# Up projection with the weights stationary: 128 tokens move instead of 256 columns of weights, and the hidden block is never turned

## The chip, the cores and the metric

The kernel runs on the 8 cores of one Trainium2 chip, one launch, each core on its own share of the tokens. The metric is the device time in microseconds of the slowest core. The times shown are medians over runs; the profile is one profiled execution, shown for the slowest of its cores.

## The reference, cut to what matters

One layer of an encoder: a mixer (neighbourhood attention and a gated linear recurrence, both fed by one input projection), its output projection with a residual, and then the part that the change is about, all in float32:

```python
h = h + jnp.einsum('bse,ed->bsd', mix, w_out[layer])
u = _rmsnorm(h, mlp_norm_w[layer])
a = jnp.square(jax.nn.relu(jnp.einsum('bsd,df->bsf', u, w_up[layer])))
h = h + jnp.einsum('bsf,fd->bsd', a, w_down[layer])
```

with `_rmsnorm(x, w) = x * rsqrt(mean(x*x) + 1e-6) * w`. There are 1024 tokens of width 1024, and the hidden width is 4096. Since the factor 1/rms of a token is positive, it may be left out ahead of the ReLU and applied after the square as 1/rms squared, up to the output of the down projection.

## The kernel before, in words

A core owns 128 tokens. Every product in float32 is made from three fp32r matmuls: each operand is split into a high part and the rest (hi and lo), and hi·hi, hi·lo and lo·hi are added up in PSUM. `product` (L1308) issues the three, from the lines L1310, L1311 and L1312. Weights come as panels of 1 MB (1024 rows by 256 columns) over SP's DMA queue into a few slots; ScalarE makes a panel's hi part (`panel_hi`, L652), VectorE its lo part in place (`split_lo`, L556). A slot is loaded again when the last unit that reads it is done.

The work stands as a list of units (`UNITS`), which TensorE walks in order; the other engines walk the same list with their own share of each unit. Tables set before which unit ScalarE (`HI_BEFORE`) and VectorE (`LO_BEFORE`, `LO_AMID`) split which panel. All waits are semaphore waits written by hand.

The stages: warm-up matmuls on zeros; the first four units, which take the first panels and the tokens in six pieces of their 1024 rows (`first_units`, L1448, one matmul of 512 columns each, L1453 to L1459); the other input projections with the recurrence and the attention between them (key units `k`, the output gate `hg`, value units `v`); the output projection in four units `wo`, each with its residual sum, a transpose of the summed block on TensorE (`turn_residual`, L1599) and the two parts of the transposed block `uT`, already times the norm's weights; then 16 up units and 16 down units, `up 0, up 1, up 2, dn 0, up 3, dn 1, ...`.

An up unit before holds 128 tokens of `uT` stationary and moves 256 columns of the panel: 8 slices of 128 rows by three matmuls, 24 in all. Its output has tokens on the partitions. ScalarE takes it through the ReLU with the scale 1/rms (L934) into `a_tok`, VectorE squares it (L1273), TensorE turns it with two transposes (`turn_hidden`, L1609), and ScalarE (L853) and VectorE (L1176) take the two parts `aT` out of PSUM. A down unit holds `aT` stationary and moves 512 columns, 12 matmuls, into two banks that gather all 16 units. At the end VectorE adds them to the residual in three parts (L1303).

Of the kernel before, what the change touches and what calls it, by code (L numbers as in the profile page):

```python
# [137 lines left out]
WARM_UP = 8  # L138
# [3 lines left out]
FIRST_PANELS = 2  # L142
ROW_TILES = (4, 5, 6, 8, 9, 10, 11, 12)
# [18 lines left out]
def split_order():  # L162
# [34 lines left out]
    for panel, within in ((("hg", 1), ("k", 7)), (("wo", 3), ("wo", 0)), (("up", 0), ("wo", 0)), (("up", 1), ("wo", 1)), (("up", 2), ("wo", 3))):  # L197
# [21 lines left out]
def hybrid_block(nc, w_first, panels, x_own, x_oth, x_win, x_rows, x_tok, consts, lev_masks, na_mask, na_bias, out):  # L219
    ctx = ExitStack()  # L220
    with ctx:
# [242 lines left out]
        a_sq_done, aT_done, aT_hi, aT_lo = sem("a_sq_done"), sem("aT_done"), sem("aT_hi"), sem("aT_lo")  # L464
# [46 lines left out]
        ORDER = (0, 1, B_OWN, *range(2, FIRST_PIECES), *range(B_2, len(X_BLOCKS)))  # L511
# [54 lines left out]
        def _(sp):  # L566
# [29 lines left out]
            for j in range(FIRST_PIECES):  # L596
                sp.dma_start(first_piece(wM_raw, j), first_piece(w_first, j)).then_inc(w0_load[j], 16)
                load_x(j)
                if j == 1:
                    load_x(B_OWN)  # L600
# [34 lines left out]
        def _(act):  # L635
# [18 lines left out]
            def tokens_hi(b):  # L654
# [5 lines left out]
                for k in range(X_BLOCKS[b][3][1] - k0):  # L660
                    if b < B_OWN and k0 + k:
                        act.activation(sq_major[:, k0 + k, :], x_part(b, 0)[:, k, :], ACT.Square).then_inc(x_sq_act, 1)
                    act.activation(x_part(b, 1)[:, k, :], x_part(b, 0)[:, k, :], ACT.Copy,
                                   scale=norm_w(k0 + k)).then_inc(x_hi_done, 1)
# [194 lines left out]
            for b in range(FIRST_PIECES):  # L859
# [3 lines left out]
                if b == 1:  # L863
                    tokens_hi(B_OWN)
# [12 lines left out]
            for u, (kind, i) in enumerate(UNITS):  # L877
# [37 lines left out]
                elif kind == "wo":  # L915
# [53 lines left out]
        def _(dve):  # L969
# [204 lines left out]
            def take_hidden(j):  # L1174
                dve.wait_ge(aT_hi, j + 1)
                dve.tensor_tensor(aT[:, j % 2, 1, :], bank[6 + j % 2][:, 0:256], aT[:, j % 2, 0, :].bitcast(F32),  # L1176
# [11 lines left out]
            for b in range(FIRST_PIECES):  # L1188
# [7 lines left out]
                if b == 1:  # L1196
# [13 lines left out]
            for u, (kind, i) in enumerate(UNITS):  # L1210
# [76 lines left out]
                for what, h in ATTENTION_AFTER.get(u, ()):  # L1287
                    if what == "mean":
# [504 lines left out]
```

## Time and profile before

| | |
|---|---|
| median of 2 runs | 342.52 us (342.39 to 342.64) |
| the profiled execution | 342.84 us |
| its span, slowest core (core 2) | 341.1 us |
| spans of the 8 cores | 339.6 to 341.1 us |
| mean granted TensorE clock | 0.994 to 1.000 of full speed |
| TensorE busy | 334.0 us, 98%, 2410 matmul records |
| weight loads busy | 305.8 us, 90%, 2410 records |
| VectorE busy | 250.7 us, 74% |
| ScalarE busy | 232.4 us, 68% |
| loaded from HBM | 72.57 MB |

A matmul of plain fp32 shows as two records, one of fp32r as one; each record has its own weight load. Records of successive matmuls overlap, since each lasts longer than the distance to the next start, so a busy share near 100% does not mean that the array has nothing to spare. For the cost of a matmul in a stream one reads the distance between starts. In rows by stretch the engines stand in the order TensorE, its weight loads, VectorE, ScalarE, GpSimd, and the clock is the granted share of full speed. Idle time in front of an instruction stands in brackets, with what ended it.

### The profile page before, as it was taken

Reading aid. Unit: us, or ns where it says so; the run is one execution under the profiler, and the core shown is the slowest. Engines: PE = TensorE matmul, PEld = TensorE weight load, DVE = VectorE, ACT = ScalarE, POOL = GpSimd, SP = SyncE. Lnnn points to the kernel's source line nnn. Section 1 sums busy time; section 2 is a strip of 40 time slices with the busy share of each in tenths; the row PEclk is TensorE's granted clock in tenths of the full one; section 3 lists DMA queues with packets and bytes.
Section 4 is the critical chain, followed back from the end, with each engine's and each line's share of the span. In section 5 each row is a group of like instructions: output and inputs, shape, how many; then the busy total and the mean of one; then the engine's idle time right before and its main releaser. Section 6 shows DMA issues by size and latency. Waiting matters only on the chain.

```text
span 341.1 us, 6006 instructions; the slowest of 8 cores (339.6 to 341.1 us)
## 1 busy us (share of the span) xinstructions
PE 334.0 (98%) x2410; PEld 305.8 (90%) x2410; DVE 250.7 (74%) x342; ACT 232.4 (68%) x354; POOL 0.2 (0%) x4
## 2 busy tenths in 40 slices
PE   8999999999999999999998999999999999999995
PEld 3788899999999999999897889999999898989984
DVE  4669977949960395898985767037789997887874
ACT  4977699989995958524265845275798767767760
POOL 0000000000000000000000000000000000000000
PEclk9999999999999999999997999999999999999999
DMA  7999915386447438312168106269999999999901
GB/s 200 271 286 343 372 67 184 140 233 224 178 139 256 147 139 300 110 20 106 37 213 261 54 17 219 92 203 321 335 332 351 328 347 340 345 340 331 335 41 62
DMA packets 14667, 73.48 MB, mean 215 GB/s; under 512 B 1648, under 2 KB 4208, under 8 KB 7344
## 3 DMA queue, kind: packets, MB, share of 16 engines
q1 hardware_dynamic: 12864, 71.30, 62.9%
q10 hardware_dynamic: 1776, 1.80, 1.9%
q8 instruction: 19, 0.31, 0.4%
q14 instruction: 8, 0.07, 0.1%
HBM read 72.57 MB, written 0.52 MB: 214 GB/s over the span
## 4 chain that ended last, share of the span: by engine, by line
PE 38%; DMA 6%; DVE 6%; issue 2%; ACT 1%; ACTq 0%; DVEq 0%
PE bank L1310 11%; PE bank L1312 11%; PE bank L1311 11%; DMA w_raw<-panels 6%; DVE w_lo L556 2%; PE bank L1580 2%; PE bank L1568 1%; PE wide L1609 1%; PE wide L1552 1%; DVE bias L1124 1%; DVE queries L1088 1%; DVE probs L1133 1%; DVE kT L1115 0%; PE wide L1590 0%; PE bank L1403 0%
## 5 line engine op out<-in xcount | busy, mean ns | idle before, releaser
L556 DVE TENSOR_TENSOR w_lo<-w_raw,w_hi 128x2048 fp32r<-128x2048 f32 x54 | 122.3, 2285 | 12.0 <-ACT w_hi L652 11.9
L652 ACT ACTIVATE w_hi<-w_raw 128x2048 fp32r<-128x2048 f32 x54 | 103.0, 1915 | 21.9 <-DMA w_raw<-panels 20.4
L1310 PE MATMUL bank<-w_hi,uT 128*128 128x256 f32 x128 | 36.3, 284 | 0.4 <-DVE uT L1171 0.4
L1310 PE MATMUL bank<-w_hi,xg_hi 128*128 128x256 f32 x128 | 36.7, 287 | 0.0
L1312 PE MATMUL bank<-w_hi,xg_lo 128*128 128x256 f32 x128 | 36.2, 283 | 0.0
L1311 PE MATMUL bank<-w_lo,xg_hi 128*128 128x256 f32 x128 | 36.2, 283 | 0.0
L1312 PE MATMUL bank<-w_hi,uT 128*128 128x256 f32 x128 | 36.0, 281 | 0.0
L1311 PE MATMUL bank<-w_lo,uT 128*128 128x256 f32 x128 | 36.0, 281 | 0.0
L1310 PE MATMUL bank<-w_hi,aT 128*128 128x512 f32 x64 | 26.5, 413 | 0.4 <-issue 0.4
L1310 PE MATMUL bank<-w_hi,xw_hi 128*128 128x256 f32 (+1 forms) x80 | 23.9, 299 | 1.5 <-DVE w_lo L556 1.5
L1312 PE MATMUL bank<-w_hi,aT 128*128 128x512 f32 x64 | 25.2, 394 | 0.0
L1310 PEld LDWEIGHTS bank<-w_hi,uT 128*128 128x128 f32 x128 | 24.1, 188 | 1.2 <-DVE uT L1171 0.7
L1311 PE MATMUL bank<-w_lo,aT 128*128 128x512 f32 x64 | 25.0, 391 | 0.0
L1311 PEld LDWEIGHTS bank<-w_lo,uT 128*128 128x128 f32 x128 | 24.1, 188 | 0.6
L1311 PEld LDWEIGHTS bank<-w_lo,xg_hi 128*128 128x128 f32 x128 | 24.6, 192 | 0.0
L1312 PEld LDWEIGHTS bank<-w_hi,xg_lo 128*128 128x128 f32 x128 | 24.5, 192 | 0.0
L1310 PEld LDWEIGHTS bank<-w_hi,xg_hi 128*128 128x128 f32 x128 | 24.5, 192 | 0.0
L1312 PEld LDWEIGHTS bank<-w_hi,uT 128*128 128x128 f32 x128 | 24.1, 188 | 0.0
L1310 PE MATMUL bank<-w_hi,xo_hi 128*128 128x256 f32 x80 | 23.5, 293 | 0.0
L1312 PE MATMUL bank<-w_hi,xw_lo 128*128 128x256 f32 (+1 forms) x80 | 23.3, 291 | 0.0
L1311 PE MATMUL bank<-w_lo,xw_hi 128*128 128x256 f32 (+1 forms) x80 | 23.2, 290 | 0.0
L1311 PE MATMUL bank<-w_lo,xo_hi 128*128 128x256 f32 x80 | 22.6, 283 | 0.0
(226 smaller groups left out, 814.6 us busy)
## 6 DMA issues: line engine op xcount, KB each, us to landing
w_raw<-panels SPq DMA_DIRECT2D x54, 1024.0 KB, 15.6
rows_in<-x_rows SPq DMA_DIRECT2D x7, 512.0 KB, 9.6
xw_raw<-x_win SPq DMA_DIRECT2D x2, 1152.0 KB, 5.8
bias<-na_bias ACTq DMA_DIRECT2D x6, 288.0 KB, 3.5
xg_raw<-x_oth SPq DMA_DIRECT2D x3, 512.0 KB, 12.6
wM_raw<-w_first SPq DMA_DIRECT2D x4, 256.0 KB, 7.1
xg_raw<-x_oth SPq DMA_DIRECT2D x4, 256.0 KB, 7.8
wM_raw<-w_first SPq DMA_DIRECT2D x2, 512.0 KB, 10.6
```

The source lines that it names most:

```text
L556: dve.tensor_tensor(w_lo[SLOT[n]][:, :], w_raw[SLOT[n]][:, :], w_hi[HI_SLOT[n]][:, :].bitcast(F32), ALU.subtract).then_inc(done, 1)
L652: act.activation(w_hi[HI_SLOT[n]][:, :], w_raw[SLOT[n]][:, :], ACT.Copy).then_inc(w_hi_done, 1)
L1088: dve.tensor_tensor(q, q, query_factor(n), ALU.mult).then_inc(lev_moved, 1)
L1124: step(dve.scalar_tensor_tensor(bias[:, half, :, :], hidden, BIG, bias[:, half, :, :], ALU.mult, ALU.subtract))
L1133: ins = dve.tensor_tensor_reduce(probs[:, h % 4, KHALF * half:KHALF * half + KHALF], wide[:, x, 0:KHALF], bias[:, half, x, :], 1.0, 3e38, ...
L1310: pe.matmul(dst, a[0], b[0], start=first, stop=False)
L1311: pe.matmul(dst, a[0], b[1], start=False, stop=False)
L1312: return pe.matmul(dst, a[1], b[0], start=False, stop=last)
L1552: ins = pe.matmul(wide[:, x, 0:KHALF], q_pairs[rows, p, :], kT[rows, p, KHALF * half:KHALF * half + KHALF], start=True, stop=True)
L1568: ins = pe.transpose(dst, probs[:, h % 4, a:a + n], ident)
L1580: ins = pe.matmul(values_bank(p // 2)[64 * x:64 * x + 64, P * (p % 2):P * (p % 2) + P], v_win[0:n, t, 64 * h:64 * h + 64], pT[0:n, h, t, : ...
L1609: ins = pe.transpose(bank[6 + j % 2][:, P * x:P * x + P], a_tok[:, j % 2, P * x:P * x + P], ident)
```

## The change

In an up unit the panel's 128 by 128 blocks are now stationary and the 128 tokens of `uT` move (`up_share`): for each of 8 slices two halves of 128 hidden columns, and for each the three matmuls hi·hi, hi·lo, lo·hi, 48 matmuls in all. The output has hidden columns on the partitions, which is what the down unit needs, so the two transposes a unit are gone. The ReLU has no scale; ScalarE and VectorE take the two parts `aT` from `a_tok`. The factor is made as 1/rms squared and applied at the output, with the residual sum. In the first up unit the first two slices of the second one run between slices 5 and 6.

With it come edits elsewhere: six warm-up matmuls instead of eight; the core's own tokens loaded, split and used behind the fourth piece instead of the second; in the first pieces the copy of the hi part ahead of the square, and matmuls ordered by operand for all four pieces of one slice; VectorE's split of the first value panel one step earlier; the last down panel's split one unit earlier.

```diff
-WARM_UP = 8
+WARM_UP = 6
...
+OWN_BEHIND = 3
...
-                          (("hv", 1), ("hv", 3)), (("k", 1), ("k", 0)), (("hg", 0), ("k", 5)), (("v", 0), ("hg", 1)), (("v", 1), ("v", 1)),
-                          (("wo", 0), ("v", 3)), (("dn", 15), ("dn", 14))):
+                          (("hv", 1), ("hv", 3)), (("k", 1), ("k", 0)), (("hg", 0), ("k", 5)), (("v", 1), ("v", 1)),
+                          (("wo", 0), ("v", 3)), (("dn", 15), ("dn", 13))):
...
-    for panel, within in ((("hg", 1), ("k", 7)), (("wo", 3), ("wo", 0)), (("up", 0), ("wo", 0)), (("up", 1), ("wo", 1)), (("up", 2), ("wo", 3))):
+    for panel, within in ((("hg", 1), ("k", 7)), (("v", 0), ("hg", 0)), (("wo", 3), ("wo", 0)), (("up", 0), ("wo", 0)), (("up", 1), ("wo", 1)), (("up", 2), ("wo", 3))):
...
-        ORDER = (0, 1, B_OWN, *range(2, FIRST_PIECES), *range(B_2, len(X_BLOCKS)))
+        ORDER = (*range(OWN_BEHIND + 1), B_OWN, *range(OWN_BEHIND + 1, FIRST_PIECES), *range(B_2, len(X_BLOCKS)))
...
             def take_hidden(j):
-                act.wait_ge(aT_done, j + 1)
+                act.wait_ge(a_sq_done, j + 1)
...
-                act.activation(aT[:, j % 2, 0, :], bank[6 + j % 2][:, 0:256], ACT.Copy).then_inc(aT_hi, 1)
+                act.activation(aT[:, j % 2, 0, :], a_tok[:, j % 2, :], ACT.Copy).then_inc(aT_hi, 1)
...
-                        inverse_root(h_rs[:, 0:1], h_ssq[:, 0:1], h_rs_done, scale=1.0 / D)
-                        act.wait_ge(h_rs_done, 1)
+                        step(act.activation(h_rs[:, 0:1], h_ssq[:, 0:1], ACT.Ln, scale=1.0 / D, bias=eps_col[:, 0:1]))
+                        act.activation(h_rs[:, 0:1], h_rs[:, 0:1], ACT.Exp, scale=-1.0).then_inc(h_rs_done, 1)
                 elif kind == "up":
                     act.wait_ge(proj_done, u + 1)
                     if i >= 2:
-                        act.wait_ge(aT_done, i - 1)
-                    act.activation(a_tok[:, i % 2, :], unit_bank(u)[:, 0:256], ACT.Relu, scale=h_rs[:, 0:1]).then_inc(act_freed, 1)
+                        act.wait_ge(aT_lo, i - 1)
+                    act.activation(a_tok[:, i % 2, :], unit_bank(u)[:, 0:256], ACT.Relu).then_inc(act_freed, 1)
...
+                        if u == UNIT[("hg", 0)]:
+                            split_lo(dve, LO_AMID[u][0], w_lo_dve)
                         qk_result(UNIT[("k", h)])
...
-                dve.tensor_tensor(h_tok[:, c0:c1], h_tok[:, c0:c1], bank[4 + c0 // 512][:, c0 % 512:c0 % 512 + c1 - c0],
-                                  ALU.add).then_inc(out_ready, 1)
+                dve.scalar_tensor_tensor(h_tok[:, c0:c1], bank[4 + c0 // 512][:, c0 % 512:c0 % 512 + c1 - c0], h_rs[:, 0:1],
+                                         h_tok[:, c0:c1], ALU.mult, ALU.add).then_inc(out_ready, 1)
...
                 elif kind == "up":
-                    for k in range(KT):
-                        if (i, k) == (0, 4):
-                            turn_residual(3)
-                        pe.wait_ge(uT_lo, k + 1)
-                        ins = product(b[:, 0:PC], [uT[:, x, k, :] for x in range(2)], panel(n, k, 0, PC), k == 0, k == KT - 1)
+                    if i == 0:
+                        up_share(u, 0, 4)
+                        turn_residual(3)
+                        up_share(u, 4, 6)
+                        pe.wait_ge(*freed(BEFORE_IN_BANK[u + 1]))
+                        wait_panel(pe, n + 1)
+                        up_share(u + 1, 0, 2)
+                    ins = up_share(u, (6, 2)[i] if i < 2 else 0, KT)
...
+            def up_share(u, k0, k1):
+
+                for k in range(k0, k1):
+                    pe.wait_ge(uT_lo, k + 1)
+                    for f in range(2):
+                        w = panel(panel_of(u), k, P * f, P * f + P)
+                        dst = unit_bank(u)[:, P * f:P * f + P]
+                        for x, y in ((0, 0), (0, 1), (1, 0)):
+                            ins = pe.matmul(dst, w[x], uT[:, y, k, :], start=(k, f, x, y) == (0, 0, 0, 0),
+                                            stop=(k, x) == (KT - 1, 1), skip_group_check=True)
+                return ins
...
-                if kind == "up" and i:
-                    turn_hidden(i - 1)
-                if (kind, i) == ("dn", FFB - 3):
-                    turn_hidden(FFB - 1)
```

Where an up unit ends and a down unit begins, TensorE's order before is this (the name behind the comma is the stationary operand; the numbers are those of the buffers):

```order
L1310 MATMUL bank<-w_hi_145,uT 128x256
L1311 MATMUL bank<-w_lo_157,uT 128x256
L1312 MATMUL bank<-w_hi_145,uT 128x256
L1609 MATMUL wide<-cst,a_tok 128x128 x2
L1310 MATMUL bank<-w_hi_144,aT 128x512
L1311 MATMUL bank<-w_lo_149,aT 128x512
L1312 MATMUL bank<-w_hi_144,aT 128x512
```

and at such a place of the changed kernel (one half of 128 hidden columns is two rows):

```order
L1503 MATMUL bank<-uT,w_hi_146 128x128 x2
L1503 MATMUL bank<-uT,w_lo_152 128x128
L1314 MATMUL bank<-w_hi_147,aT 128x512
L1315 MATMUL bank<-w_lo_150,aT 128x512
L1316 MATMUL bank<-w_hi_147,aT 128x512
```

The operands of the up matmuls have changed places, each has 128 columns where it had 256, and the transposes between the two units are gone.

On VectorE, around the first output gate unit `hg 0`, the split of the first value panel (`w_lo_151`) stands before behind the last key result (`kT`):

```order
L1133 ISA probs,half_min<-wide,bias 128x288
L1133 ISA half_min 128x1
L1115 SCALAR_TENSOR_TENSOR kT<-qk_raw_121,cst,qk_sq_118 128x288
L556 TENSOR_TENSOR w_lo_151<-w_raw_135,w_hi_144 128x2048
L1143 COPY pT<-bank 64x128
L1124 SCALAR_TENSOR_TENSOR bias<-key_mask,bias 128x576
```

and in the changed kernel ahead of it:

```order
L1134 ISA probs,half_min<-wide,bias 128x288
L1134 ISA half_min 128x1
L557 TENSOR_TENSOR w_lo_151<-w_raw_135,w_hi_144 128x2048
L1116 SCALAR_TENSOR_TENSOR kT<-qk_raw_121,cst,qk_sq_118 128x288
L1144 COPY pT<-bank 64x128
L1125 SCALAR_TENSOR_TENSOR bias<-key_mask,bias 128x576
```

The split has moved past the one instruction that waits for ScalarE there.

## Rows read from the trace of the kernel before

**Rows 1.** By stretch: its us; busy us (instructions) of each engine; clock, DMA share, GB/s.
```profile
242.00:270.00 28.00, 27.55 (x197) 25.77 (x196) 24.70 (x25) 23.36 (x29) 0.00 (x0) 1.00 1.00 341
270.00:300.00 30.00, 30.00 (x195) 27.28 (x194) 27.03 (x22) 21.46 (x21) 0.00 (x0) 1.00 0.99 344
```

**Rows 2.** Timeline, TensorE, one up and one down unit: start us, length us, instruction.
```profile
289.95 0.28 PE L1310 MATMUL bank<-w_hi,uT 128*128 128x256 f32 x1
...
292.66 0.28 PE L1312 MATMUL bank<-w_hi,uT 128*128 128x256 f32 x1
...
292.78 0.38 PE L1609 MATMUL wide<-cst,a_tok 128*128 128x128 f32 x2
...
292.92 0.47 PE L1310 MATMUL bank<-w_hi,aT 128*128 128x512 f32 x1
...
293.23 0.39 PE L1311 MATMUL bank<-w_lo,aT 128*128 128x512 f32 x1
...
295.75 0.28 PE L1310 MATMUL bank<-w_hi,uT 128*128 128x256 f32 x1
```

**Rows 3.** Timeline, two chains of short matmuls; then the second's stretch, columns of Rows 1.
```profile
38.55 0.86 PEld L1326 LDWEIGHTS wide<-cst,rs_oth 128*128 128x128 f32 x7 [0.24 <-issue]
39.33 0.30 PEld L1326 LDWEIGHTS wide<-cst,rs_own 128*128 128x128 f32 x2
39.55 0.19 PEld L1310 LDWEIGHTS bank<-w_hi,xg_hi 128*128 128x128 f32 x1
...
38.55 0.95 PE L1326 MATMUL wide<-cst,rs_oth 128*128 128x2 f32 x8
...
116.41 5.52 PE L1505 MATMUL wide<-h_v,keys 128*128 128x128 f32 x48
121.76 1.06 PE L1505 MATMUL bank<-h_v,keys 128*128 128x128 f32 x8
122.58 0.37 PE L1310 MATMUL bank<-w_hi,xo_hi 128*128 128x256 f32 x1
...
116.40:122.50 6.10, 6.10 (x57) 6.10 (x56) 4.19 (x4) 6.10 (x8) 0.00 (x0) 1.00 0.64 242
```

**Rows 4.** Weight loads by shape (second shape: the load): count, busy us, mean ns.
```profile
L1311 PEld LDWEIGHTS bank<-w_lo,uT 128*128 128x128 f32 x128 | 24.1, 188 | 0.6
...
L1505 PEld LDWEIGHTS wide<-h_v,keys 128*128 128x128 f32 x48 | 5.4, 192 | 0.0
...
L1310 PEld LDWEIGHTS bank<-w_hi,xw_hi 128*64 128x64 f32 x16 | 2.2, 135 | 0.4 <-issue 0.4
```

**Rows 5.** Timeline, the start: warm-up, first operand, first matmul.
```profile
6.13 0.72 ACT L663 ACTIVATE xg_hi<-xg_raw,cst 128x512 fp32r<-128x512 f32 x1 [1.41 <-DMA xg_raw<-x_oth]
...
9.16 0.19 PEld L1615 LDWEIGHTS wide<-warm 128*128 128x128 f32 x1 [0.24 <-issue]
9.59 0.19 PEld L1615 LDWEIGHTS wide<-warm 128*128 128x128 f32 x1 [0.24 <-issue]
...
10.05 1.49 PE L1453 MATMUL bank<-xg_hi,wM_hi 128*128 128x512 f32 x4
```

**Rows 6.** Timeline around the first value unit; then its stretch, columns of Rows 1.
```profile
179.79 0.52 DVE L1115 SCALAR_TENSOR_TENSOR kT<-qk_raw,cst,qk_sq 128x288 f32<-128x288 f32 x1 [1.47 <-ACT qk_sq L668]
180.23 2.29 DVE L556 TENSOR_TENSOR w_lo<-w_raw,w_hi 128x2048 fp32r<-128x2048 f32 x1
...
182.77 0.36 PE L1310 MATMUL bank<-w_hi,xw_hi 128*128 128x256 f32 x1 [1.49 <-DVE w_lo L556]
...
186.49 0.28 PE L1310 MATMUL bank<-w_hi,xw_hi 128*128 128x256 f32 x1
...
182.60:187.30 4.70, 4.53 (x25) 4.57 (x26) 1.78 (x7) 2.59 (x5) 0.00 (x0) 0.64 0.84 263
```

**Rows 7.** Timeline, TensorE's waits in the first up and the last down unit.
```profile
245.12 0.39 PE L1310 MATMUL bank<-w_hi,uT 128*128 128x256 f32 x1 [0.45 <-DVE uT L1171]
...
334.93 0.47 PE L1310 MATMUL bank<-w_hi,aT 128*128 128x512 f32 x1 [0.41 <-issue]
```

More of the change, by code:

```diff
@@ L598, in _ @@
                 load_x(j)
-                if j == 1:
+                if j == OWN_BEHIND:
                     load_x(B_OWN)
@@ L1349, in unit @@
                 n = panel_of(u)
-                if BEFORE_IN_BANK.get(u) is not None and (kind, i) != ("wo", 1):
+                if BEFORE_IN_BANK.get(u) is not None and (kind, i) not in (("wo", 1), ("up", 1)):
                     pe.wait_ge(*freed(BEFORE_IN_BANK[u]))
-                if n and u == FIRST_UNIT[n] and (kind, i) != ("wo", 1):
+                if n and u == FIRST_UNIT[n] and (kind, i) not in (("wo", 1), ("up", 1)):
                     wait_panel(pe, n)
@@ L1448, in first_units @@
             def first_units():
-                pe.wait_ge(w_hi_done, 1)
-                pe.wait_ge(x_hi_done, 1)
-                for h in range(HG):
-                    pe.matmul(unit_bank(h)[:, :], wM_hi[:, 0, P * h:P * h + P], xg_hi[0][:, 0, :], start=True, stop=False)
-                pe.wait_ge(w_lo_dve, 1)
-                for h in range(HG):
-                    pe.matmul(unit_bank(h)[:, :], wM_lo[:, 0, P * h:P * h + P], xg_hi[0][:, 0, :], start=False, stop=False)
-                pe.wait_ge(x_lo_done, 1)
@@ L1458, in first_units @@
-                for h in range(HG):
-                    pe.matmul(unit_bank(h)[:, :], wM_hi[:, 0, P * h:P * h + P], xg_lo[0][:, 0, :], start=False, stop=False)
-                for piece in range(1, FIRST_PIECES):
-                    pe.wait_ge(w_hi_done, piece + 1)
-                    pe.wait_ge(w_lo_dve, piece + 1)
+                for piece in range(FIRST_PIECES):
                     ks = range(PIECE_ENDS[piece], PIECE_ENDS[piece + 1])
-                    for k in ks:
-                        pe.wait_ge(x_lo_done, before_block(piece) + k - ks[0] + 1)
+                    if len(ks) == 1:
+                        k = ks[0]
+                        pe.wait_ge(w_hi_done, piece + 1)
+                        pe.wait_ge(x_hi_done, before_block(piece) + 1)
@@ L1466, in first_units @@
                         for h in range(HG):
-                            ins = product(unit_bank(h)[:, :], major_panel(k, P * h, P * h + P), [xg_hi[0][:, k, :], xg_lo[0][:, k, :]],
-                                          False, k == KT - 1)
-                            if k == KT - 1:
-                                ins.then_inc(proj_done, 1)
-                    for k in range(0 if piece == 1 else ks[0], ks[-1] + 1):
+                            pe.matmul(unit_bank(h)[:, :], wM_hi[:, k, P * h:P * h + P], xg_hi[0][:, k, :], start=k == 0, stop=False)
@@ new lines, in first_units @@
+                        pe.wait_ge(w_lo_dve, piece + 1)
+                        for h in range(HG):
+                            pe.matmul(unit_bank(h)[:, :], wM_lo[:, k, P * h:P * h + P], xg_hi[0][:, k, :], start=False, stop=False)
+                        pe.wait_ge(x_lo_done, before_block(piece) + 1)
+                        for h in range(HG):
+                            pe.matmul(unit_bank(h)[:, :], wM_hi[:, k, P * h:P * h + P], xg_lo[0][:, k, :], start=False, stop=False)
+                    else:
+                        pe.wait_ge(w_hi_done, piece + 1)
+                        pe.wait_ge(w_lo_dve, piece + 1)
+                        for k in ks:
+                            pe.wait_ge(x_lo_done, before_block(piece) + k - ks[0] + 1)
+                            for h in range(HG):
+                                ins = product(unit_bank(h)[:, :], major_panel(k, P * h, P * h + P), [xg_hi[0][:, k, :], xg_lo[0][:, k, :]],
+                                              False, k == KT - 1)
+                                if k == KT - 1:
+                                    ins.then_inc(proj_done, 1)
@@ L1472, in first_units @@
+                    for k in range(0 if piece == OWN_BEHIND else ks[0], ks[-1] + 1) if piece >= OWN_BEHIND else ():
                         pe.wait_ge(x_lo_done, before_block(B_OWN) + k + 1)
@@ L1600, in turn_residual @@
                 ins.then_inc(uT_done, 1)
-            def turn_hidden(j):
-                pe.wait_ge(a_sq_done, j + 1)
-                if j >= 2:
-                    pe.wait_ge(aT_lo, j - 1)
-                else:
-                    pe.wait_ge(uT_lo, 2 * (3 + j))
-                for x in range(2):
-                    ins = pe.transpose(bank[6 + j % 2][:, P * x:P * x + P], a_tok[:, j % 2, P * x:P * x + P], ident)
-                ins.then_inc(aT_done, 1)
             pe.wait_ge(warm_ready, 1)
```

13 lines of the change are left out of this document (7 added, 6 removed).

## The prediction, made before the changed kernel was run

> **What bounds the kernel now.** I read the busy time by stage first [rows 1]. From 242 to 300 us, in the feed-forward part, TensorE is busy nearly all the time at the full clock, VectorE is idle some 3 us of each stretch, and the DMA engines stand at a share of about 1.00. So a matmul that is added there costs its own time, as long as the panels keep coming. A busy time of TensorE adds up overlapping matmuls, so I take costs from starts, not from durations. One pair of units, up and down, runs from 289.95 to 295.75: 5.80 us [rows 2]. The 24 up matmuls of 256 columns start at 289.95 and the transposes behind them at 292.78: 2.83/24 = 0.118 us each. Down matmuls of 512 columns start every 0.23, eleven of them from 293.23 to 295.75. So in this stage time follows the moving columns: 0.118 for 256, 0.23 for 512.
>
> **The up projection (the main term).** The change splits each of the 384 matmuls of 256 moving columns into two of 128, so 768, and each still loads 128 columns of weights. By columns alone that would cost nothing. But the loads double, from 384 to 768, and a load has a price of its own. The trace has one place where nothing else counts: five statistics matmuls (ten records) with two moving columns [rows 3]. Their weight loads start at 38.55, then at 39.33 seven loads later, and the next line's load starts at 39.55: 9 loads in 1.00 us, 0.111 each, with almost nothing streaming. A chain of matmuls with 128 columns both loaded and moving gives the same from another side: 56 records from 116.41 to 122.58, 0.110 each.
>
> Those are plain fp32; are the loads of the up projection, in fp32r, alike? In duration, yes [rows 4]: 188 ns for fp32r against 192 ns, and a load of 64 columns takes 135. So a load grows by (188-135)/64 = 0.83 ns a column, 0.106 us for 128. At 256 moving columns this hides behind the matmul (0.118); at 128 it does not. I take 0.111 us for each of the 768, the nearest row. The ends: 0.106 (the slope) and 0.120 (the stage's own 0.118 shows that its matmuls run a little over their columns, and may keep doing so). That is 768 x 0.111 = 85.2 against 384 x 0.118 = 45.3: **+39.9 us** (+36.1 to +46.9).
>
> The Trainium skill (TensorE: Matmul & The Clock Gate, section "Weight-path perf modes — Fast Weight Load (FWL) and DoubleRow") speaks against a part of this: a load of 128 weights of a type other than FP32 gets a fast mode, measured there at about twice the speed. If fp32r counted as such a type, an estimate from that page would be 0.056 us a load, and the up projection would cost no more than now. The trace disagrees: the fp32r load of 188 ns is as long as the fp32 load of 192.
>
> **The transposes of the hidden block.** Sixteen pairs on TensorE go. From the last up matmul (292.66) to the second down matmul (293.23) are 0.57 us, of which 0.118 and 0.23 are those matmuls: 0.22 a pair [rows 2], **-3.5 us**. The copies that took the turned block out of PSUM stay, one on ScalarE and one on VectorE a unit, now from SBUF. I cost that at nothing: VectorE is not the bound with 24.70 busy of 28 us now [rows 1], and a pair of units will last 2.3 us longer.
>
> **The square root.** The factor 1/rms leaves the ReLU and becomes one factor at the output, in the same three final VectorE operations. Nothing comes or goes on the path; the wait of ScalarE for it ends long before.
>
> **Side edits.** (a) Two of eight warm-up matmuls go. A warm-up matmul is two records of 0.43 us, and the first real matmul starts only at 10.05, though its operands are written by 6.85 [rows 5]. That gives 4 x 0.43 = **-1.7 us**. The own tokens move behind the fourth piece, their DMA too: half a MB less lies ahead of pieces three and four on SP's queue, but ScalarE's square and copies and VectorE's differences of the own tokens now stand ahead of the fifth piece's. If the fifth piece is late for that, TensorE waits there and a part of the 1.7 goes; I count half as the low end. (b) The VectorE split of the first value panel is put ahead of the last key result. Now TensorE idles 1.49 us for it, until 182.77; then the clock stands for a while at its lower level (1.2 GHz; the stretch has a mean of 0.64 of full speed): 18 matmuls from 182.77 to 186.49 take 3.72 us where 18 x 0.120 = 2.16 would do [rows 6]. VectorE has 1.47 us idle right where the split goes, and the key result that it pushes back is not needed for several units. I take both losses as gone: **-3.0 us**. (c) The second up unit's first slices run in the wait for the last residual slices, 0.45 us, and the last down panel is split one unit earlier, 0.41 us [rows 7]: **-0.9 us**.
>
> **Sum.** The profiled execution took 342.84 us (span 341.1; the median of the two runs shown is 342.52, 0.1% less). 342.84 + 39.9 - 3.5 - 1.7 - 3.0 - 0.9 = 373.6. I forecast **374 us**. Its own range is 370 (loads at 0.106) to 383 (0.120, and half of the side gains of a and b lost further down): slower by 8 to 12%.
>
> **Rivals.**
>
> *The loads stay hidden* (not slower). If a matmul of 128 columns needs only its columns, 0.059 us, the up projection costs 45.3 as now and the gains are left. But then the panels bound: at 344 GB/s [rows 1] two panels of 1.05 MB take 6.10 us, more than the 5.58 that a pair would need, so the transposes' 3.5 is not paid out, only what comes earlier or at the end: 342.84 - 1.7 - 3.0 - 0.9 = 337.2 (333.7 if the loads keep up). It decides as soon as a load takes under 0.06 us. For it: in [rows 2] nothing shows a load as a cost. Against it: the 0.111 with two columns. Between this and my case lie all prices from 0.059 to 0.111. Chance 0.12.
>
> The Trainium skill (same page, section "Back-to-back issue gap") gives about 81 ns for a sustained stream of a load and a matmul of 128 columns; an estimate from it is 62.2 us for the up projection and about 351 us in all, and no stream of this width and type is in the trace.
>
> *A narrow fp32r matmul runs as plain fp32 does.* A plain fp32 matmul of 128 columns is two records of 0.111, so 0.222. No fp32r matmul in the trace moves fewer than 256 columns, so nothing there excludes it. 768 x 0.222 = 170.5 instead of 85.2: 459 us. Against it: at 256 and 512 columns fp32r follows its columns with no fixed part that would show such a step. Chance 0.08.
>
> *The clock falls in the new stage.* It stood at the lower level once in the trace behind a wait [rows 6], and there a matmul started every 0.207. If the up units ran so, 768 x 0.207 = 159.0: 447 us; less if it falls only in part. Against it: the 56 records of 128 columns in [rows 3] ran at the full level. Chance 0.06.
>
> **Chances and range.** My forecast has 0.74. With the loads hidden it makes 0.86 between 334 and 383, and the two rivals above 440 stay out. What this measurement can tell from no change is about 2%, so 335.7 to 349.4 us. Faster: 0.05 (the lower part of the first rival, and luck with the side edits); within: 0.09; slower: 0.86.
>
> **What would show it.** Right: weight loads in the up units still near 188 ns and starting every 0.11 us, an up unit of 5.3 us, no transposes behind it, DMA share under 1 in the stage, TensorE still without waits. Load starts every 0.06 with waits for panels would show the first rival, 0.22 at the full clock the second, a granted clock under 1 the third. A main term off by more than 7 us would be a load's price that is neither 0.106 nor 0.120; a first matmul at 8.3 us and no idle time before the first value unit would confirm (a) and (b).

## The result: 392.07 us, where 374 us was forecast

The changed kernel takes 392.07 us in the median (391.15 to 392.44, 11 runs), the kernel before, measured beside it, 342.44 us (342.02 to 342.82, 10 runs): a ratio of 1.145 (1.143 to 1.146). Slower was forecast, by 31 us; it became 50.

In every one of the changed kernel's 14 executions there, the profiled one included, one to three pairs of cores ran for part of the time at a lower granted clock, and the slowest core sets the time; in two later comparisons, each on a chip of its own, in the executions in which all cores kept the full clock, the same kernel took 374.31 to 375.69 and 373.42 to 374.04 us, with ratios to the kernel before of 1.090 (1.086 to 1.094) and 1.087 (1.086 to 1.089).

So there are two questions: whether the 31 us are what the forecast said they were, and where the other 18 come from. The list of cores of the profiled execution (391.62 us) separates them: span and mean granted clock of each core.

```profile
core 0: 389.8 us, clock 0.923
core 1: 388.9 us, clock 0.923
core 2: 371.6 us, clock 1.000
...
core 7: 370.9 us, clock 0.999
```

Six cores end 18 us before the other two. Add the 1.74 us that lie outside the span before (342.84 less 341.1), and core 2 stands for 373.3 us; the sum of the forecast was 373.6.

**Where cores 0 and 1 lose 18 us.** The page's line of clock by slice (core 0), then the execution cut in three stretches, first core 0, then core 2 over the same work (us; busy us and count of instructions of TensorE, its weight loads, VectorE, ScalarE, GpSimd; clock; DMA share; GB/s):

```profile
PEclk9988888888888888889999999999999999999999
```

```profile
0.00:16.40 16.40, 14.95 (x43) 9.22 (x44) 7.04 (x15) 9.26 (x15) 0.20 (x4) 1.00 0.85 232
16.50:175.60 159.10, 159.10 (x1073) 153.52 (x1072) 106.91 (x153) 109.99 (x195) 0.00 (x0) 0.81 0.52 175
175.80:389.00 213.20, 210.86 (x1644) 195.22 (x1642) 137.05 (x175) 111.30 (x146) 0.00 (x0) 1.00 0.58 196
```

```profile
0.00:16.40 16.40, 14.95 (x45) 9.40 (x46) 7.07 (x16) 9.29 (x16) 0.20 (x4) 1.00 0.87 241
16.50:157.40 140.90, 140.90 (x1075) 135.95 (x1074) 106.72 (x153) 109.71 (x194) 0.00 (x0) 1.00 0.65 196
157.50:371.00 213.50, 210.71 (x1640) 194.88 (x1639) 136.97 (x175) 110.91 (x146) 0.00 (x0) 1.00 0.65 196
```

The same thousand matmuls, with the same splits beside them, take 159.1 us on core 0 and 140.9 on core 2: 18.2 us. After them the cores need 213.2 and 213.5 us. It was no wait: TensorE is busy in both stretches from end to end, and over the whole span of core 0 it has one wait only, the one for the zeros of the warm-up (us in total, times, longest), as on core 2. What differs is the clock, 0.81 of full speed against 1.00; the lower share of the DMA engines (0.52 against 0.65) goes with the longer time. In core 0's timeline matmuls of 256 columns start every 0.133 us (0.40 for three), where core 2 takes 0.120. Core 0's wait, and a piece of its timeline:

```profile
PE wide L1627 <- DVE warm L1180: 1.5, 1, 1.5
```

```profile
53.84 0.30 PE L1314 MATMUL bank<-xg_hi,w_hi 128*128 128x256 f32 x1
53.97 0.30 PE L1315 MATMUL bank<-xg_lo,w_hi 128*128 128x256 f32 x1
54.11 0.30 PE L1316 MATMUL bank<-xg_hi,w_lo 128*128 128x256 f32 x1
54.24 0.30 PE L1314 MATMUL bank<-xg_hi,w_hi 128*128 128x256 f32 x1
```

And the stretch ends at 175.6 us, while the up projection begins only at 256 us on core 0: it could bring the fall, if at all, only from one execution to the next.

**The stage that was forecast** (core 2, answering to [rows 1, 2, 4]): two stretches, the start and end of an up unit and of its down unit, and the loads of the high weights over all 16 units (shortest, median, longest in ns).

```profile
242.00:270.00 28.00, 28.00 (x228) 26.98 (x227) 20.64 (x17) 17.38 (x17) 0.00 (x0) 1.00 1.00 329
270.00:300.00 30.00, 30.00 (x220) 27.96 (x220) 20.18 (x16) 17.20 (x16) 0.00 (x0) 1.00 0.88 262
```

```profile
289.39 0.34 PE L1503 MATMUL bank<-uT,w_hi 128*128 128x128 f32 x2
...
294.58 0.27 PE L1503 MATMUL bank<-uT,w_lo 128*128 128x128 f32 x1
294.70 0.45 PE L1314 MATMUL bank<-w_hi,aT 128*128 128x512 f32 x1
...
297.51 0.33 PE L1503 MATMUL bank<-uT,w_hi 128*128 128x128 f32 x2
```

```profile
L1503 PEld LDWEIGHTS bank<-uT,w_hi x512: 187/192/192, 237.7 to 359.4; 128*128 128x128 f32 x171
```

From 289.39 to 294.70 are 5.31 us for 48 matmuls: 0.111 each, at the full clock. A pair of units lasts 8.12 us where it lasted 5.80 in [rows 2]. That pair before was a short one: the first up matmuls of twelve pairs in a row stand at these places, first in the kernel before, then in the changed one.

```profile
254.91 0.28 PE L1310 MATMUL bank<-w_hi,uT 128*128 128x256 f32 x1
...
324.92 0.28 PE L1310 MATMUL bank<-w_hi,uT 128*128 128x256 f32 x1
```

```profile
256.90 0.34 PE L1503 MATMUL bank<-uT,w_hi 128*128 128x128 f32 x2
...
354.38 0.33 PE L1503 MATMUL bank<-uT,w_hi 128*128 128x128 f32 x2
```

That is 70.01/12 = 5.83 us a pair before and 97.48/12 = 8.12 after, 2.29 more. The share of the DMA engines falls to 0.88, VectorE from 27.03 to 20.18 us of 30 [rows 1]: what had stood close beside TensorE stands clear of it. TensorE's only wait on this core is the one for the warm-up's zeros, and the first value unit follows the scores without idling (the 256-column matmuls 0.12 apart from the second on, unlike [rows 6]):

```profile
PE wide L1627 <- DVE warm L1180: 1.4, 1, 1.4
```

```profile
179.09 0.76 PE L1574 MATMUL wide<-kT,q_pairs 64*128 64x288 f32 x4
179.78 0.39 PE L1314 MATMUL bank<-w_hi,xw_hi 128*128 128x256 f32 x1
180.00 0.28 PE L1315 MATMUL bank<-w_lo,xw_hi 128*128 128x256 f32 x1
180.12 0.28 PE L1316 MATMUL bank<-w_hi,xw_lo 128*128 128x256 f32 x1
```

### The profile page after: what moved, and what is told of

It reads as the page before. It is cut to its first block, busy times and chain, and to the rows that moved or that the text cites. A ratio compares the mean times of both kernels' runs of the same rounds, so it can differ in the third digit from the quotient of the medians.

```text
span 389.8 us, 6687 instructions; the slowest of 8 cores (370.6 to 389.8 us)
## 1 busy us (share of the span) xinstructions
PE 385.2 (99%) x2758; PEld 358.2 (92%) x2758; DVE 251.2 (64%) x342; ACT 230.8 (59%) x354; POOL 0.2 (0%) x4
## 4 chain that ended last, share of the span: by engine, by line
PE 99%; DVE 0%; DVEq 0%; issue 0%
PE bank L1503 22%; PE bank L1314 20%; PE bank L1316 19%; PE bank L1315 19%; PE wide L1627 2%; PE bank L1550 2%; PE wide L1527 2%; PE bank L1562 1%; PE bank L1602 1%; PE wide L1574 1%; PE bank L1590 1%; PE bank L1470 1%; PE bank L1467 1%; PE bank L1464 1%; PE bank L1514 1%; PE bank L1399 1%
## 5 line engine op out<-in xcount | busy, mean ns | idle before, releaser
L1503 PE MATMUL bank<-uT,w_hi 128*128 128x128 f32 x512 | 85.9, 274 | 0.0
L1503 PEld LDWEIGHTS bank<-uT,w_hi 128*128 128x128 f32 x512 | 78.7, 192 | 1.1
L1503 PE MATMUL bank<-uT,w_lo 128*128 128x128 f32 x256 | 70.4, 275 | 0.0
L1503 PEld LDWEIGHTS bank<-uT,w_lo 128*128 128x128 f32 x256 | 49.1, 192 | 0.0
L935 ACT ACTIVATE a_tok<-bank 128x256 f32<-128x256 f32 x16 | 6.1, 384 | 54.7 <-PE bank L1503 54.7
L1274 DVE TENSOR_TENSOR a_tok<-a_tok 128x256 f32<-128x256 f32 x16 | 6.8, 426 | 43.0 <-ACT a_tok L935 43.0
L1314 PEld LDWEIGHTS bank<-w_hi,xg_hi 128*128 128x128 f32 x128 | 28.2, 220 | 0.0
L1315 PEld LDWEIGHTS bank<-w_lo,xg_hi 128*128 128x128 f32 x128 | 28.2, 220 | 0.0
L1316 PEld LDWEIGHTS bank<-w_hi,xg_lo 128*128 128x128 f32 x128 | 28.2, 220 | 0.0
L1316 PE MATMUL bank<-w_hi,xo_lo 128*128 128x256 f32 x80 | 24.0, 300 | 0.0
```

The costliest lines, as they stand in the source:

```text
L1274: dve.tensor_tensor(a, a, a, ALU.mult).then_inc(a_sq_done, 1)
L1314: pe.matmul(dst, a[0], b[0], start=first, stop=False)
L1315: pe.matmul(dst, a[0], b[1], start=False, stop=False)
L1316: return pe.matmul(dst, a[1], b[0], start=False, stop=last)
L1503: ins = pe.matmul(dst, w[x], uT[:, y, k, :], start=(k, f, x, y) == (0, 0, 0, 0), stop=(k, x) == (KT - 1, 1), skip_group_check=True)
```

## The experiments

Two things were to be shown: that the load sets the price of an up matmul, and what brings the lower clock. "Falls" below means that a pair of cores runs at 0.81 as above. Times of cores are of those at the full clock, as medians over the runs of one comparison, unless said otherwise.

### The price of a load

**Half the moving columns (e4).** The loads are whole, half the tokens' columns are left out of the up output; the start is that of the kernel before.

```diff
-                        dst = unit_bank(u)[:, P * f:P * f + P]
+                        dst = unit_bank(u)[:, P * f:P * f + P // 2]
...
-                            ins = pe.matmul(dst, w[x], uT[:, y, k, :], start=...
+                            ins = pe.matmul(dst, w[x], uT[:, y, k, 0:P // 2], start=...
```

> As e1_start_back, but each of the 768 up matmuls moves only 64 of the 128 tokens and still loads 128 by 128 weights; the other half of the up projection's output is left out. If the weight loads set the price (0.111 us each): an up unit stays at 5.3 us and an undisturbed core near 373 us. If the moving columns set it: an up unit falls to about 2.7 us and the core to about 331 us or the loads' bound near 337.

Measured: 438.8 and 422.06 us, slower than with all columns; no core was undisturbed, so the expected 373 us of such a core can't be read. The list of cores, then core 0: two stretches (columns as above; the clock is the third number from the end), and a piece of its timeline at each clock:

```profile
core 0: 417.9 us, clock 0.886
...
core 7: 420.1 us, clock 0.882
```

```profile
244.00:271.00 27.00, 27.00 (x117) 26.03 (x118) 11.61 (x10) 12.96 (x13) 0.00 (x0) 0.50 0.68 232
...
281.00:288.00 7.00, 7.00 (x57) 6.70 (x55) 3.50 (x2) 2.21 (x2) 0.00 (x0) 0.98 0.81 287
```

```profile
261.92 0.61 PE L1500 MATMUL bank<-uT,w_hi 128*128 128x64 f32 x2
262.35 0.40 PE L1500 MATMUL bank<-uT,w_lo 128*128 128x64 f32 x1
262.56 0.61 PE L1500 MATMUL bank<-uT,w_hi 128*128 128x64 f32 x2
...
282.97 0.39 PE L1500 MATMUL bank<-uT,w_hi 128*128 128x64 f32 x2
283.19 0.28 PE L1500 MATMUL bank<-uT,w_lo 128*128 128x64 f32 x1
283.31 0.39 PE L1500 MATMUL bank<-uT,w_hi 128*128 128x64 f32 x2
```

At the full clock three matmuls take 283.31 - 282.97 = 0.34 us, 0.113 each, with half the columns as with all: the columns are not the price. At 261.92 us they take 0.64, 0.213 each. There the granted clock is at its lower level of 1.2 GHz, 0.50 of full speed from 244 to 271 us, though TensorE is busy all the time and waits for nothing after the first pieces; later the clock goes to and fro between the two levels, on all eight cores. That is the third rival of the prediction: with 64 moving columns it set in, with 128 in no profiled execution. What brings it with 64 is not shown.

**Half the weight columns (h3).** Each load brings 64 columns, 128 tokens move; half the hidden values are left out.

```diff
-                        w = panel(panel_of(u), k, P * f, P * f + P)
-                        dst = unit_bank(u)[:, P * f:P * f + P]
+                        w = panel(panel_of(u), k, P * f, P * f + P // 2)
+                        dst = unit_bank(u)[0:P // 2, P * f:P * f + P]
```

> The changed kernel with half the stationary columns in the up projection: each load brings 64 columns in place of 128, the same 128 tokens move, and the other half of the hidden values is left out. Theory (the load sets the price of an up matmul, 0.111 us): the start-to-start time falls to 0.053 to 0.065 us, what 128 moving columns took in the kernel before, an up unit from 5.31 to 2.6 to 3.1 us, and the cores at full clock reach 327 to 336 us of span if the transfers behind the down units then allow it. Rival (a fixed price for each load, whatever its columns, or for each matmul): 0.10 us or more and an up unit over 4.8 us stay. Where the clock falls in the up stage, the matmuls at full clock alone are read.

Measured: 339.32 us, spans 334.0 to 337.5. Core 2's timeline, its loads over all units, and TensorE's longest wait (us in total, times, longest):

```profile
273.82 0.22 PE L1503 MATMUL bank<-uT,w_lo 128*64 128x128 f32 x1
273.88 0.28 PE L1503 MATMUL bank<-uT,w_hi 128*64 128x128 f32 x2
274.00 0.22 PE L1503 MATMUL bank<-uT,w_lo 128*64 128x128 f32 x1
```

```profile
L1503 PEld LDWEIGHTS bank<-uT,w_hi x512: 133/136/140, 237.5 to 324.6; 128*64 128x64 f32 x171
```

```profile
PE bank L1314 <- DVE aT L1177: 3.8, 7, 1.1
```

Three matmuls in 0.18 us, 0.060 each: halving the load halves the price, and 128 moving columns cost no more than that. Now TensorE waits for VectorE's `aT`, 3.8 us. Behind this wait stand the panels: the chain that ended last runs, in the up and down units, for 43.3 us over their transfers,

```profile
270.18 20.56 DMA w_raw<-panels
...
299.79 22.73 DMA w_raw<-panels
```

and from 242 to 300 us the DMA engines have a share of 1.00 and 0.99 at 327 and 331 GB/s. So the panels are the next bound, as the first rival of the prediction had it.

**One load saved in three (h5).** The high weights stay for the tokens' high and low part; the two halves of the result are not added.

```diff
-                        dst = unit_bank(u)[:, P * f:P * f + P]
-                        for x, y in ((0, 0), (0, 1), (1, 0)):
-                            ins = pe.matmul(dst, w[x], uT[:, y, k, :], ...
+                        dst = unit_bank(u)[:, 2 * P * f:2 * P * f + 2 * P]
+                        pe.matmul(dst, w[0], uT[:, :, k, :], start=(k, f) == (0, 0), stop=False, ...)
+                        ins = pe.matmul(dst[:, 0:P], w[1], uT[:, 0, k, :], start=False, ...)
```

> The changed kernel with one load saved in three in the up projection: the high part of the weights is loaded once and 256 columns move over it (the high and the low part of the tokens), the low part is loaded once for 128 columns; the two halves of the result are not added, so part of the hidden values is left out. Theory (a full load costs 0.111 us when less than that moves over it): 16 x (0.118 + 0.111) = 3.7 us for an up unit in place of 5.31, and 16 x 1.65 = 26 us less than the changed kernel's cores at full clock, so 345 us of span. Rival (the price is of the matmul instruction or of the columns, not of the load): with two instructions in place of three for the same columns, 0.16 us for each of the larger ones, an up unit of 4.3 to 4.9 us and 356 us or more.

Measured: 347.3 us, spans 343.2 to 345.5. Core 2:

```profile
283.82 0.22 PE L1503 MATMUL bank<-uT,w_lo 128*128 128x128 f32 x1
283.87 0.33 PE L1502 MATMUL bank<-uT,w_hi 128*128 128x256 f32 x1
284.05 0.22 PE L1503 MATMUL bank<-uT,w_lo 128*128 128x128 f32 x1
284.10 0.34 PE L1502 MATMUL bank<-uT,w_hi 128*128 128x256 f32 x1
```

Two loads and 384 columns from 283.87 to 284.10: 0.23 us, against 0.33 for the three loads over the same columns. The matmuls start in unequal steps (0.05 and 0.18), but the loads themselves in even ones, at 283.82, 283.93 and 284.05; so it is the loads, 0.11 to 0.12 each, that set the pace. The prices that were expected hold in their sum, 345 us of span.

### The edits outside the up projection

**All of them but the up projection (f1, and j4 again), and without the new start (f2).**

```diff
-WARM_UP = 8
+WARM_UP = 6
...
-                          (("wo", 0), ("v", 3)), (("dn", 15), ("dn", 14))):
+                          (("wo", 0), ("v", 3)), (("dn", 15), ("dn", 13))):
```

f1 and j4 have all of the change's edits outside the up stage (the diff shows two of them); f2 has only the table of splits as changed, and the split ahead of the key result.

> The changed kernel with the up projection, the transposes of its output and the scaling turned back to the form before: the new start, the split of the value panel's low part and the earlier panel 15 of the down weights stay. Theory (the up units' weight loads cost 39.9 us, the rest of the change gains): the cores at full clock run 5 to 7 us under the kernel before, so about 337 us, and 36 us under the changed kernel's cores at full clock (373). Rival (the edits outside the up stage lost time or gained nothing): 342 us at full clock. On the clock, theory S (the new start, with its matmuls a microsecond earlier and denser, sets off the fall to 0.8125 between 15 and 175 us): pairs of cores fall here in nearly every run, 337 + 18 = 355 us, while the kernel before on the same chip keeps 1.00 and stays at 342.5. Theory C (the fall belongs to the chip or the moment, not to the kernel): this kernel and the kernel before fall about equally often, both by 17 to 19 us when they do, or neither does.

> The kernel before with two edits alone: the low part of value panel 0 split ahead of the key mean, and panel 15 of the down weights taken one unit earlier. The start is that of the kernel before. Theory: the wait of 1.49 us at 181 us and the 1.56 us of low clock behind it go, so 339.5 us with the clock at 1.00. Rival: the split moves to a place where something else is late (the key mean's result behind it), and 342 us stay. On the clock, theory S (the new start sets the fall off): this kernel falls no more often than the kernel before. Theory C (chip or moment): the three kernels of this call fall about equally often.

> The kernel f1 unaltered: all edits of the change but the up projection, the new start among them. Cores at full clock 334.5 to 336.5 us. If the new start by itself raises the number of falls: more than the kernel before in the same rounds and clearly more than j1. If not: as many as the kernel before.

Measured, cores at full clock: before 339.7, f2 337.6, f1 335.4 us of span, all on one chip. So the value split and the earlier down panel gain 2.1 us, the start 2.2. j4, on another chip, is 339.35 us in the median, a ratio of 0.987 (0.986 to 0.988): in executions without a fall the side edits by themselves make the kernel 1.3% faster than before, less than the 2% that would count as a change here.

**The start turned back (e1), alone on the kernel before (e2), and eight warm-ups only (e3).** e3 is the changed kernel with the first pair of lines, e1 with both and the old order of matmuls and splits in the first pieces; e2 is the kernel before with the new start.

```diff
-WARM_UP = 6
+WARM_UP = 8
...
-OWN_BEHIND = 3
+OWN_BEHIND = 1
```

> The changed kernel with the whole start as it was before: eight warm-up matmuls, own tokens behind the second piece, square ahead of the hi copy, the old order of the first matmuls. Theory S (the new start brings pairs of cores to a granted clock of 0.8125 from 16 us on for 159 us, which costs 18 us): all eight cores at a mean clock above 0.99, slowest span 373 us, time 373.3 + 1.7 = 375 us. Rival U (the up units with their doubled weight loads do it, in the execution before, and the clock falls at the start of the next): two or more cores at 0.92 as now, spans up to 391, time 394 us.

> The kernel before with the new start alone; up units as before, with tokens stationary. Theory S: in every run at least one pair of cores at a mean clock near 0.91 (159 us at 0.8125), slowest time 341 + 18 = 359 us, undisturbed cores 1.7 us faster than before (span 339.3). Rival U: no core under 0.99, time 340.8 us.

> The changed kernel with eight warm-up matmuls instead of six, own tokens and the order of the first matmuls as in the change. If the two missing warm-up matmuls (the first real matmul at 8.3 us instead of 10.05) are what brings the lower clock: all cores above 0.99 and 375 us. If it is the new order of the first pieces: pairs of cores at 0.92 and 393 us. Rival U: 393 us too.

Measured, cores at full clock: e1 373.4, e3 372.8, e2 338.0 and the kernel before beside them 340.4 us; the changed kernel 371.2 (on two other chips). Eight warm-ups instead of six cost 1.6, the rest of the old start 0.6. On the clock these three could not decide: with the old start (e1) no fall was expected if the new one brings it, but here even the kernel before fell, in 6 of 7.

### The fall of the clock

Chips differ, so each comparison is read by itself. h1 and i3 are the changed kernel unaltered, h2 is e1 again. h4 and i1 are f2, and i2 is e1, with six matmuls of 256 zero columns among the first real ones, behind the 4th, 8th, 12th, 18th, 36th and 51st (the diff shows the first):

```diff
+            def ease():
+                pe.matmul(bank[7][:, 0:256], warm[:, 0:P], warm[:, 0:256], start=True, stop=True)
...
                     pe.matmul(unit_bank(h)[:, :], wM_hi[:, 0, P * h:P * h + P], xg_hi[0][:, 0, :], start=True, stop=False)
+                ease()
```

j1 is f1 with six of them, one behind each of the first six groups of four real matmuls; j3 is f2 with the first three; j2 is f2 with `WARM_UP = 11`, which begins the real work 2.6 us later, about what six zero matmuls take, and thins nothing.

> The changed kernel, unaltered, on the same chip and in the same rounds as the three below. Cores at full clock: 371 to 372 us of span. Theory S (its new start sets off the fall of the clock to 0.8125 from about 15 to 175 us on pairs of cores): at least nine runs in ten have a fallen pair, 392 us. Theory C (chip or moment): it falls as often as the kernel with the old start beside it and as the kernel before.

> The changed kernel with its whole start turned back to the form before (the same edit as e1). Cores at full clock 372.5 to 374 us. Theory S: falls no more often than the kernel before on this chip, so its runs without a fall, near 375.5 us, are at least a third as common as those of the kernel before. Theory C: as often as the changed kernel beside it. A third reading (U: the slower up stage itself, through what one execution leaves to the next): it falls far more often than the kernel before, old start or not.

> The kernel before with the value split and the earlier down panel (as f2), and with a matmul of 256 zero columns behind each group of four real ones in the first twelve such groups' place (six in all), which thins the real work while the first pieces come in. Cores at full clock: f2's 337 to 338 plus 6 x 0.43 us at most, 337 to 341 us of span. Theory S in its wider form (a steep rise of real matmul work in the first 15 us sets the fall off): falls clearly less often than the kernel before in the same rounds. Theory C: as often as the kernel before.

> The kernel h4 unaltered (the value split, the earlier down panel, and six matmuls of zero columns among the first real ones) on what may be another chip. Cores at full clock 339 to 342 us. Wider theory S (how steeply real matmul work rises in the first 15 us decides whether pairs of cores fall to 0.8125): fewer falls than the kernel before in the same rounds, at most half as many where that one falls in half its runs or more. Theory C: as many.

> The changed kernel with the start of the kernel before and the six matmuls of zero columns: its up projection is the changed one. Cores at full clock 372 to 376 us. Wider theory S: falls in fewer than a third of its runs while the changed kernel beside it falls in most, so about 376 us where that one takes 392. Theory C: as often as the changed kernel. Theory U (the heavier up stage brings the fall): as often as the changed kernel, and more than i1.

> The changed kernel unaltered, in the same rounds as i2. Theory S: a fallen pair of cores in most runs, more than in i2 and in the kernel before, 392 us. Theory C: the same share of runs as those two.

> All edits of the change but the up projection (as f1, with the new start), and six matmuls of 256 zero columns, one behind each group of four real matmuls of the first two slices. Cores at full clock: f1's 334.5 to 336 plus 2.5, 337 to 339 us of span, 340 in all. Theory S (the steepness of the real work in the first 15 us): no falls or next to none, so 340 us against 343 to 361 for the kernel before, faster than it in either state. Theory D (only the hour at which the real work begins counts): this one begins as early as f1 and falls as often as j4 beside it.

> The kernel f2 with eleven warm-up matmuls in place of eight: the real work begins 3 x 0.86 = 2.6 us later and is then as dense as before, so it spends the time of the eased start without thinning the real work. Cores at full clock 339 to 341 us of span. Theory S (the thinning counts): falls about as often as the kernel before. Theory D (the delay counts, or the longer stretch of zero matmuls ahead): as rarely as i1, no falls or next to none.

> The kernel f2 with three matmuls of zero columns instead of h4's six, all among the first twelve real matmuls. Cores at full clock 338.3 to 339.5 us of span (1.3 more than f2). Theory S: fewer falls than the kernel before, if three are enough; if as many as before, the later three matter.

Measured: executions with a fall, of all, by comparison (with the few of other forms, which stand below).

| comparison | kernel before | new start | old start, other edits | eased or later start |
|---|---|---|---|---|
| the result | 0 of 10 | changed 14 of 14 | | |
| second | 6 of 7 | e2 6 of 6, e3 (eight warm-ups) 6 of 6 | e1 5 of 6 | |
| third | 7 of 14 | f1 6 of 7 | f2 5 of 11 | |
| fourth | 6 of 17 | h1 4 of 7 | h2 1 of 5 | h4 1 of 12 |
| fifth | 9 of 17 | i3 2 of 6 | | i1 0 of 12, i2 0 of 4 |
| sixth | 1 of 20 | j4 1 of 5 | | j1 0 of 6, j2 0 of 12, j3 1 of 9 |

In the five kernels with a profiled fall (the changed one, e1, e2, e3, f2) it looks the same. Here e2, the kernel before with another start: its fallen pair, and the stretch on core 2, again 0.81 for 160 us and over as many matmuls:

```profile
core 2: 357.0 us, clock 0.916
core 3: 356.5 us, clock 0.914
```

```profile
14.30:174.70 160.40, 160.40 (x1074) 154.47 (x1074) 106.99 (x152) 111.45 (x196) 0.00 (x0) 0.81 0.56 180
```

What follows:

- *The up projection is not needed for the fall and did not raise its share.* The kernel before falls too, and the profiled falls are over before the up units begin. On the same chips the changed up projection with the old start (e1, h2) fell in 6 of 11, the kernel before in 12 of 24; i2 has it and fell in none of 4. In the comparison of the result neither part of the change was run alone.
- *The chip or the moment has a large say.* The unaltered kernel before goes from 0 of 10 to 6 of 7.
- *The start very likely has a say.* In the fifth comparison the eased start fell in none of 16 executions, with either up projection, where the kernel before fell in 9 of 17; if i1 and the kernel before were equally likely to fall, and each execution for itself, none of 12 beside 9 of 17 would come out about once in 400 times. h4 points the same way, less clearly (1 of 12 beside 6 of 17); f2, the same kernel without the zeros, had fallen in 5 of 11 beside 7 of 14 on another chip. The price is 2.6 us (340.2 against f2's 337.6 at full clock, on different chips), or 2.8 on one chip (j1's 339.0 against j4's 336.2). In i1's timeline below a group of four real matmuls and a zero one lasts 12.84 - 11.48 = 1.36 us where four at 0.23 are 0.92: 0.44 each, six of them 2.6.
- *Whether the new start by itself raises the odds stays open.* In five of six comparisons kernels with it (uneased) fell in a larger share than the kernel before, in the fifth in a smaller one. The first, 14 of 14 against 0 of 10, is the one clear case, and there the new start and the new up projection came together.
- *Whether thinner work or its later beginning helps stays open.* j1 and j2 did not fall, but on that chip the kernel before hardly did.

The eased start (i1, core 2):

```profile
11.24 0.59 PE L1451 MATMUL wide<-warm 128*128 128x256 f32 x2
11.48 1.28 PE L1462 MATMUL bank<-xg_hi,wM_lo 128*128 128x512 f32 x4
12.60 0.59 PE L1451 MATMUL wide<-warm 128*128 128x256 f32 x2
12.84 1.28 PE L1466 MATMUL bank<-xg_lo,wM_hi 128*128 128x512 f32 x4
```

The two falls of h4 and j3 (386.24 and 384.85 us) were of another, rarer form, all four cores of a die at mean clocks of 0.81 to 0.85, seen also once in e2, f1, h1 and i3; easing does not exclude it. Four more executions, two of them of the kernel before, had pairs at mean clocks of neither form (0.86 to 0.91, 0.93 to 0.98).

In executions without a fall the ratios to the kernel before were 0.993 for f2, 1.001 and 1.000 for h4 and i1, 0.999 for j2, 0.996 for j3, and, with the changed up projection, 1.097 for h2 and 1.101 for i2. So what easing costs is what f2 gains. j1 keeps a part of the side edits' gain: 342.03 us, 0.995 of the kernel before (0.994 to 0.997), without a fall in 6 executions; that it is safe from one is not shown, as the kernel before fell in only 1 of 20 beside it. None is faster than the kernel before by 2%.

## Why the prediction was wrong, step by step

- **The clock (the step that failed).** The sum was made against an execution whose cores had 0.994 to 1.000 of full speed, and took that for the changed kernel too, in every stage but one: the only rival on the clock placed a fall in the up units, at the lower level of [rows 6], with 447 us and a chance of 0.06. The clock fell elsewhere (16.5 to 175.6 us), to another value (0.81), with TensorE busy before and in it, and cost 18.2 us. No term, rival or end of the range held that; 383 is 9 us too low. What sets the fall off stays open.

  The Trainium skill (TensorE: Matmul & The Clock Gate, section "Seeing it yourself") tells of a peak-current limiter that takes a whole die to 13/16 of the clock once a third core of it starts dense matmuls, holds it there while the load lasts, and is not tripped by all-zero operands. The value agrees with the trace's 0.81. The rest agrees only in part: here pairs of cores fell, and whole dies rarely; the clock was back at 1.00 after 159 us, with TensorE as busy as before; and with all eight cores at work the kernel before went without a fall in 10 of 10 and in 19 of 20 executions. It was a rival to be weighed, and the prediction did not have it.
- **The price of a load: held.** 0.111 was taken and 0.111 measured; e4, h3 and h5 show that it is the load's. The Trainium skill's 81 ns (same page, section "Back-to-back issue gap") does not hold for these operands (0.111 us), and the fast load of its section "Weight-path perf modes — Fast Weight Load (FWL) and DoubleRow" does not appear: 192 ns here, where the plain fp32 loads of [rows 4] have 192.
- **Up projection and transposes together:** forecast 36.4 us (39.9 less 3.5), measured 16 x 2.29 = 36.6.
- **Warm-ups and start (a):** forecast -1.7, measured -2.2. The own tokens behind the fourth piece cost nothing; the halving for the low end was not needed.
- **Value split (b) and the last down panel:** forecast -3.0 and -0.41, measured -2.1. The waits of 1.49 and 0.41 went. The 1.56 us of low clock were over-counted: in the profiled execution two cores of eight had that dip (mean clock 0.994), and without it the slowest core is only the next one, 340.6 us instead of 341.1. This miss and that of (a) go opposite ways, which is luck, and part of why 373.3 us on core 2 lies so near the sum of 373.6.
- **The wait in the first up unit (c):** 0.45 forecast, and gone.
- **Loads stay hidden, and narrow fp32r as plain fp32:** both excluded by 0.111. That the panels bound next, as the first rival had it, h3 bears out, at 327 to 331 GB/s.

## What to carry to other kernels

A float32 product with 128 columns stationary pays for the load, 0.111 us, when too few columns move to cover it (128 do not, 256 do at 0.118): choose the operand that moves by which is wider, or let more columns move over each load, as in h5 (which leaves out the sum of the two halves, and so what that would cost). Before a forecast on all cores, look at the granted clock of every core in several executions and on more than one chip, and put the fall of a pair of cores into the range with its price; the ten executions of the kernel before beside the result would not have shown it. A gain on the slowest core counts only down to the next slowest.

## What was not expected of the hardware

- A pair of neighbouring cores at a granted clock of 0.81 from 14 to 17 us into the execution and for 159 to 161 us, in all five kernels with a profiled fall; 256-column matmuls start every 0.133 us then.
- In e4 TensorE was granted 0.50 for 27 us, and again for shorter stretches, in the up and down units although the profile has it busy throughout; the changed kernel, h3 and h5 had 1.00 there.
- Six matmuls of zeros among the first 51 real ones went with no fall in 16 executions, on a chip where the kernel before fell in 9 of 17, and with one in 12 on another, where it fell in 6 of 17.
